# Differential attention on one core: one key tile in four of the long heads multiplied from high and low parts

**Trace summary.** The page is one execution under the profiler, slowest core; times in us unless marked ns, Lnnn a source line. Parts: engine busy times, 40 slices in busy tenths (PEclk is TensorE's granted clock), DMA queues, the critical chain, the costliest instruction groups (busy, mean ns, idle before and its releaser), DMA issues. The chain is left out here.

```text
span 3303.5 us, 50996 instructions
## 1 busy us (share of the span) xinstructions
PE 3235.2 (98%) x19052; PEld 2542.8 (77%) x19052; DVE 2013.7 (61%) x4622; ACT 1329.1 (40%) x2170; POOL 1083.1 (33%) x491
## 2 busy tenths in 40 slices
PE   8999999999999999999999997999999999999998
PEld 6888888887888888888877775666666667888887
DVE  3322312225676667666758788888888668556654
ACT  3111111114344334433423336677777665223421
POOL 3322313243333333333333334555555442000000
PEclk9999999999999999999999999999999999999999
DMA  6545445466454444544448985121221368667561
GB/s 227 188 160 190 156 155 188 159 199 221 132 196 145 160 165 143 199 141 134 139 151 281 332 259 158 61 77 39 83 77 39 115 210 300 227 209 249 175 217 70
DMA packets 319014, 555.63 MB, mean 168 GB/s; under 512 B 35694, under 2 KB 115438, under 8 KB 318768
## 3 DMA queue, kind: packets, MB, share of 16 engines
q1 hardware_dynamic: 267296, 471.66, 43.6%
q10 hardware_dynamic: 51472, 80.71, 6.6%
HBM read 382.43 MB, written 169.82 MB: 167 GB/s over the span
## 5 line engine op out<-in xcount | busy, mean ns | idle before, releaser
L794 POOL TENSOR_TENSOR glaf_w_lo<-early_raw,glaf_w_hi 128x1024 fp32r<-128x1024 f32 x140 | 345.0, 2465 | 612.0 <-ACT glaf_w_hi L768 610.4
L823 PE MATMUL glaf_dense_acc<-h_hi,glaf_w_hi 128*128 128x512 f32 x1120 | 449.7, 401 | 1.4 <-POOL glaf_w_lo L794 0.9
L823 PE MATMUL glaf_dense_acc<-h_lo,glaf_w_hi 128*128 128x512 f32 x1120 | 438.2, 391 | 0.0
L823 PE MATMUL glaf_dense_acc<-h_hi,glaf_w_lo 128*128 128x512 f32 x1120 | 436.1, 390 | 0.0
L1890 DVE CUSTOM_DVE_ANT_0 front_p<-diff_s_ps,ahead_table 128x512 f32<-128x512 f32 x544 | 346.8, 686 | 57.6 <-PE diff_s_ps L1743 55.3
L566 POOL TENSOR_TENSOR proj_w_lo<-early_raw,proj_w_hi 128x1024 fp32r<-128x1024 f32 x84 | 202.8, 2414 | 477.3 <-DVE proj_w_hi L516 477.3
L1827 ACT ACTIVATE front_p<-front_p,diff_neg_max 128x2048 f32<-128x2048 f32 (+1 forms) x160 | 278.6, 1742 | 7.4 <-DVE diff_neg_max L1898 7.3
L1767 PE MATMUL diff_oT_ps<-diff_aT,diff_v 128*128 128x512 f32 x544 | 273.0, 603 | 6.9 <-ACT diff_aT L1820 6.9
L226 PE MATMUL proj_acc<-h_hi,proj_w_hi 128*128 128x512 f32 x672 | 263.3, 392 | 0.6 <-POOL proj_w_lo L566 0.6
L228 PE MATMUL proj_acc<-h_hi,proj_w_lo 128*128 128x512 f32 x672 | 262.0, 390 | 0.0
L227 PE MATMUL proj_acc<-h_lo,proj_w_hi 128*128 128x512 f32 x672 | 261.8, 390 | 0.0
(11 more groups left out here) (221 smaller groups left out, 7117.3 us busy)
## 6 DMA issues: line engine op xcount, KB each, us to landing
early_raw<-in_w_zg SPq DMA_DIRECT2D x180, 512.0 KB, 4.1
early_raw<-in_w_stream SPq DMA_DIRECT2D x80, 512.0 KB, 3.6
scratch_zg<-glaf_dense_out SPq DMA_DIRECT2D x140, 256.0 KB, 2.2
items_raw<-in_w_br SPq DMA_DIRECT2D x120, 256.0 KB, 2.8
merge_gate<-scratch_zg SPq DMA_DIRECT2D x120, 256.0 KB, 3.4
scratch_featT<-proj_out ACTq DMA_DIRECT2D x80, 256.0 KB, 2.3
items_br_hi<-scratch_item_hi SPq DMA_DIRECT2D x60, 256.0 KB, 5.6
items_br_lo<-scratch_item_lo SPq DMA_DIRECT2D x60, 256.0 KB, 6.6
```

Of the source, the lines that this page charges most:

```text
L794: pool.tensor_tensor(self.w_lo[:, s], self.raw[:, u % self.RAW], self.w_hi[:, s], ALU.subtract).then_inc(self.lo_split, 1)
L823: done = pe.matmul(self.acc[:, u % self.banks], a, x, start=i == 0, stop=i == self.PER - 1)
```

**Starting point.**

- median of 3 runs: 3306.93 us (3306.9 to 3307.99)
- the profiled execution: 3305.3 us, span 3303.5 us
- PE busy: 3235.2 us (98%)
- PE weight loads busy: 2542.8 us (77%)
- DVE busy: 2013.7 us (61%)
- ACT busy: 1329.1 us (40%)
- POOL busy: 1083.1 us (33%)
- mean granted TensorE clock: 0.994
- L1767, value products: busy, x544: 273.0 us
- L1890, bias and maximum: busy, x544: 346.8 us
- L1820, evacuation of transposes: busy, x272: 159.2 us

**Task.**

```python
def diff_attention(q, k, v, lam_params, g_norm, lambda_init):
    ...
    def block(inp):
        qblk, t0 = inp
        tq = t0.astype(jnp.float32) + jnp.arange(Q_BLOCK, dtype=jnp.float32)
        bias = -slopes[:, None, None] * jnp.abs(tq[:, None] - pos[None, :])
        s = jnp.einsum('ibhqd,ibhkd->ibhqk', qblk, kh) + bias
        p = jax.nn.softmax(s, axis=-1)
        a = p[0] - lam * p[1]
        return jnp.einsum('bhqk,bhkv->bhqv', a, vh)
    o = lax.map(block, (qb, starts))
    ...
    o = rmsnorm(o, g_norm) * (1.0 - lambda_init)
```

**Patch.** In the long heads, the third of the four key tiles that a turn handles (PARTED = 2) is multiplied with the values as three fp32r products of rounded high parts and low parts, in place of one fp32 product. ScalarE's evacuation writes the high part `aT_hi` in place of `aT`; VectorE writes the low part as the PSUM tile less `aT_hi`, between the bias of chunk 2 and that of chunk 3. Once in each long head, ScalarE and VectorE also split the values of these tiles into `v_hi` and `v_lo`. The low parts lie over memory of `v` and `aT`, at the same addresses as the tensors allocated next (`beneath`). In the cross-attention phase, two late turns of VectorE's part are added to its program.

```diff
+    def beneath(self, name, shape, dtype=FP32, side="left"):
+
+        with self.nc.sbuf_tensor(f"{self.phase}_{name}", shape, dtype, side=side) as under_the_next_one:
+            return under_the_next_one
...
@@ -1507,6 +1512,7 @@
         gla_stores = gla.stores
         m.allocated += [semaphore for semaphore, _ in gla_stores]
         HD, G, LAG, TMAX, KC, SLOTS = 64, 4, 5, max(SEQS), 512, 3
+        QUARTERS, PARTED = TMAX // KC, 2
 
         heads = [(sum(SEQS[:g]), T, h) for g, T in enumerate(SEQS) for h in range(H)]
         groups = [(n, first + c * CH) for n, (first, T, h) in enumerate(heads) for c in range(T // CH)]
@@ -1520,8 +1526,10 @@
         keys = [(n, c) for n, (_, T, _) in enumerate(heads) for c in range(T // KC)]
         k, q_high, q_low, table = ahead.k, ahead.q_high, ahead.q_low, ahead.table
         p = front.p
+        v_lo = m.beneath("v_lo", [P, 2, TMAX // P, P], FP32R)
         v = m.sb("v", [P, 2, TMAX // P, P])
         a = m.sb("a", [P, 2, G, TMAX])
+        aT_lo = m.beneath("aT_lo", [P, 2, G * P], FP32R)
         aT = m.sb("aT", [P, 2, G * P])
         lam_in = m.sb("lam_in", [P, 2, 2, HD])
         outT = m.sb("outT", [P, G * P])
@@ -1539,6 +1547,8 @@
         inverse = m.sb("inverse", [P, SLOTS])
         ratio = m.sb("ratio", [P, SLOTS])
         stat = m.sb("stat", [P, 4, G])
+        v_hi = m.sb("v_hi", [P, 2, QUARTERS, P], FP32R)
+        aT_hi = m.sb("aT_hi", [P, G * P], FP32R)
 
         s_ps = m.ps("s_ps", [P, 2, 2, KC])
         t_ps = m.ps("t_ps", [P, 2, G * P])
@@ -1562,6 +1572,8 @@
         far_done = m.sem("far_done")
         turned = m.sem("turned")
         aT_ready = m.sem("aT_ready")
+        aT_low = m.sem("aT_low")
+        v_high, v_low = m.sem("v_high"), m.sem("v_low")
         values_done = m.sem("values_done")
         outT_ready = m.sem("outT_ready")
         sq_ready = m.sem("sq_ready")
@@ -1611,6 +1623,26 @@
 
         LAST = TURNS + LAG + 1
         OWN = LAST - 3
+
+        def in_parts(t, c):
+            o = old_of(t)
+            return c == PARTED and o is not None and o.units == QUARTERS
+
+        part_units = [old_of(t).k0 + PARTED for t in range(TURNS + LAG) if in_parts(t, PARTED)]
+
+        def parts_until(unit):
+            return sum(u <= unit for u in part_units)
+
+        def splits_at(t):
+            for head in range(len(heads)):
+                if units[first_group[head]] == QUARTERS and t == G * first_group[head] + QUARTERS - 1:
+                    return head
+            return None
+
+        LONG = [head for head, (_, T, _) in enumerate(heads) if T == TMAX]
+
+        def in_quarters(buffer, head):
+            return buffer[:, head % 2].rearrange("p (q c) v -> p q c v", c=QUARTERS)[:, :, PARTED]
 
         def store(sp, g):
             head, t0 = groups[g]
@@ -1752,6 +1784,8 @@
                     pe.wait_ge(far_done, G * (o.g + 1))
                 if unit >= 2:
                     pe.wait_ge(aT_ready, unit - 1)
+                if unit - 2 in part_units:
+                    pe.wait_ge(aT_low, parts_until(unit - 2))
                 for j in range(G):
                     done = pe.transpose(t_ps[:, unit % 2, j * P:(j + 1) * P], a[:, o.g % 2, j, kt * P:(kt + 1) * P], ident[:, :])
                 done.then_inc(turned, 1)
@@ -1764,6 +1798,11 @@
                         pe.wait_ge(v_in[o.head % 2], (o.head // 2 + 1) * 16)
                     pe.wait_ge(outT_ready, o.g)
                 pe.wait_ge(aT_ready, unit + 1)
+                if unit in part_units:
+                    pe.wait_ge(v_low, LONG.index(o.head) + 1)
+                    pe.wait_ge(aT_low, parts_until(unit))
+                    product3(pe, oT_ps[:, :], v_hi[:, o.head % 2, o.quarter], v_lo[:, o.head % 2, kt], aT_hi[:, :], aT_lo[:, unit % 2], kt == 0, kt == o.nk - 1).then_inc(values_done, 1)
+                    return
                 pe.matmul(oT_ps[:, :], v[:, o.head % 2, kt], aT[:, unit % 2], start=kt == 0, stop=kt == o.nk - 1).then_inc(values_done, 1)
 
             def sum_squares(g):
@@ -1817,7 +1856,7 @@
             act.wait_ge(turned, unit + 1)
             if unit >= 2:
                 act.wait_ge(values_done, unit - 1)
-            act.activation(aT[:, unit % 2], t_ps[:, unit % 2], ACT.Copy).then_inc(aT_ready, 1)
+            act.activation(aT_hi[:, :] if unit in part_units else aT[:, unit % 2], t_ps[:, unit % 2], ACT.Copy).then_inc(aT_ready, 1)
 
         def act_turn(act, t):
             def exponentials(o, i):
@@ -1857,6 +1896,10 @@
                 evacuate(act, t, c)
             if closing(t - 1) is not None:
                 high_output(closing(t - 1))
+            if splits_at(t) is not None:
+                head = splits_at(t)
+                act.wait_ge(v_in[head % 2], (head // 2 + 1) * 16)
+                act.activation(v_hi[:, head % 2], in_quarters(v, head), ACT.Copy).then_inc(v_high, 1)
 
         @block.scalar
         def _(act):
@@ -1937,10 +1980,16 @@
                 dve.wait_ge(z_in[g % 2], 16 * (g // 2 + 1))
                 dve.tensor_tensor(y[:, :], y[:, :], z[:, g % 2], ALU.mult).then_inc(gated, 1)
 
+            def low_of_turned(unit):
+                dve.wait_ge(aT_ready, unit + 1)
+                dve.tensor_tensor(aT_lo[:, unit % 2], t_ps[:, unit % 2], aT_hi[:, :], ALU.subtract).then_inc(aT_low, 1)
+
             n, e = Turn(t), Turn(t - 1) if 1 <= t <= TURNS else None
             nu = n.units if n.live else 0
             for c in range(nu):
                 bias_max(n, c)
+                if in_parts(t, c):
+                    low_of_turned(old_of(t).k0 + c)
                 if c == 1 and closing(t) is not None:
                     normalise(closing(t))
                 if c == 1 and closing(t - 1) is not None:
@@ -1949,12 +1998,18 @@
                 normalise(closing(t))
             if nu < 2 and closing(t - 1) is not None:
                 scale_output(closing(t - 1))
+            if nu == 0 and in_parts(t, PARTED):
+                low_of_turned(old_of(t).k0 + PARTED)
             if n.live:
                 maximum(n)
             if t == 0:
                 mixing_weight()
             if e:
                 combine(e)
+            if splits_at(t) is not None:
+                head = splits_at(t)
+                dve.wait_ge(v_high, LONG.index(head) + 1)
+                dve.tensor_tensor(in_quarters(v_lo, head), in_quarters(v, head), v_hi[:, head % 2], ALU.subtract).then_inc(v_low, 1)
 
         @block.vector
         def _(dve):
@@ -2227,6 +2282,8 @@
             for n in range(N + BEHIND + 1):
                 if n < N:
                     maximum(n)
+                if n < 2:
+                    diff.dve_turn(dve, CLOSE + n)
                 if n == LAG - 1:
                     diff.dve_turn(dve, CLOSE + 2)
                 if 0 <= n - 1 < N:
```

**Forecast.** TensorE was taken to bound the long heads. Each four-turn group costs +1.6 - 4 x 0.2 = +0.8 us, 16 groups +13 us; splits and late turns add 1 to 3 us: +15 us, 3321 us, range 3304 to 3340.

**Outcome.** The edit cost 0.78% of the run time.

| | before | after |
|---|---|---|
| median | 3306.91 us (3306.58 to 3307.99, 4 runs) | 3332.44 us (3330.74 to 3335.86, 4 runs) |
| ratio, 95% interval | | 1.0078 [1.0065, 1.0091] |
| span of the profiled execution | 3303.5 us | 3331.2 us |
| granted TensorE clock | 0.994 | 0.993 |
| DVE busy | 2013.7 us | 2056.9 us |

The account below looks back on a forecast made before the run.

Parts of the forecast that it names:

- The main cause: Normalising turn: TensorE's third value product waits for the subtraction and starts near 2300.2 instead of 2298.61, 1.6 us late.
- The next turn inherits that; its own subtraction hides behind it: Turn after the normalising one: it takes over the 1.6 us late start, and its own subtraction adds no further delay.
- TensorE saves about 0.2 us a turn, 13 us over 64 turns: Long turns: three fp32r products (0.69 us) replace one fp32 product (0.91 us), saving TensorE 13 us in all.
- no stall, no slack: Ordinary turn: the subtraction ends near 2288.65, just before the product's former start at 2288.76, so TensorE does not wait.
- The prediction's last term: Long heads: the value splits and turns where the subtraction lands just late add 1 to 3 us.
- The strongest way to the other side: Long-head groups: VectorE's idle eighth absorbs the late start, the 13 us saving stays, 3294 us; faster by over 0.2%: 0.13.

**Why the prediction was right about the direction, and where its sum was off.**

I had forecast 3321 us, slower by 14; it took 3332.44 against 3306.91 us, ratio 1.0078 [1.0065, 1.0091], slower by 25.5. The measured time lies inside the range.

**The main cause, named rightly: once in every four turns TensorE stands still until VectorE has made the low part.** Once in every group of four turns VectorE normalises an older group's output between the bias of chunk 1 and that of chunk 2. The subtraction stands behind all that, TensorE's third value product waits for it, and TensorE works through its products in order. The prediction said 1.6 us of delay there; in the trace the product starts 1.71 us later than it could (TensorE idle for 1.54 of them), the three products give 0.19 us back (0.77 for 0.96), and with 0.05 us lost at its start the turn grew from 10.71 to 12.28 us. Fifteen such turns are 23.5 us; the stretch of long-head turns (16 to 78) grew by 21.9 (576.4 to 598.3 us), since the other turns gave a little back. With the change made in that turn alone, a quarter of its places, the kernel took 3326.35 us, 22.4 above the kernel before. With all the subtractions made but no product waiting for them it took 3309.71 us, ratio 1.0013 [1.0003, 1.0022].

**"The next turn inherits that; its own subtraction hides behind it": right, and the reason is worth more than the step.** The next turn is the one in which VectorE scales the output that it has normalised. From the first bias of the normalising turn to the end of the scaling turn's subtraction, 17.26 us, VectorE waits for another engine only once, for 0.27 us, and that second subtraction ends 0.09 us before the product is due. Had the delay of the first turn not been there, the second would have had one. Two runs show it. With the change left out of the normalising turn the kernel still took 3316.0 us, 12.1 above, because the product of the scaling turn now started 0.81 us late. With the subtraction put ahead of chunk 2's bias the product's delay fell from 1.71 to 0.90 us and one of 1.1 us appeared in the next turn, and the kernel took 3332.67 us, no better. So with both subtractions made, VectorE's chain of work over both turns is the limit, and an earlier place in the queue only moves the time in which TensorE stands still. With the normalising turn alone changed it is not: VectorE had 0.9 us to spare in the scaling turn and the kernel still lost 22.4 us, by the place of the one subtraction.

**"TensorE saves about 0.2 us a turn, 13 us over 64 turns": this term was mis-sized, and it is where the sum went wrong.** The saving measured in ordinary turns was 0.04 us. In the prediction's own terms, a group was to cost 1.6 less 0.8 us; it cost 1.57, in which the normalising turn's saving is already taken off, less 0.13. The saving went in three ways.

- The fp32 product was priced at 0.91 us, from a pair of products at the end of a normalising turn. There, the second follows the first by 0.96 us, because the first one's weights waited for ScalarE's copy; in the other turns it is 0.86. The Trainium skill's page FP8 and Floating Point Precision, section TensorE Precision Notes, says that a true fp32 product takes four passes through the array; the ratio of 0.86 us to the 0.23 us of one fp32r product (3.7) is near that. Three passes in place of four would leave a quarter of the 0.86 us, 0.2 us (an estimate from that page); 0.17 us (0.86 less 0.69) was the most that any run showed outside the normalising turn.
- The three products were priced at 0.69 us. They take that only when the operands are there early: with the low part replaced by the high part, which leaves VectorE's subtraction out, the three took 0.69 us outside the normalising turn and the first one's weights were loaded 0.24 us ahead. In the change the subtraction of an ordinary turn ends about 0.1 us before the product is due; its weights are loaded 0.03 us ahead, it starts 0.04 us late, and three products take 0.77 us. The Trainium skill's page TensorE: Matmul & The Clock Gate, section Step-by-step: what each phase is for, says that weight loads are pulled ahead of products in flight; the trace agrees where the operands are early (0.24 us ahead), and a load behind the kernel's wait for the low part, which stands ahead of load and product, came only 0.03 us ahead. I had read "no stall, no slack" from the trace and then counted the whole saving.
- In the normalising turns the saving was there, 0.19 us, but it only made good that the delay was larger than 1.6 us. By itself it is worth nothing there: with the short products and no subtraction these turns stayed at 10.71 us, because their first transposes wait for VectorE to combine the last block of `a` and started 2.41 us into the turn instead of 2.26.

Put together with measured terms: 15 x 1.57 us, less 43 x about 0.045 us, and 0.6 us by which the turn grew in which the first long head's values are split (VectorE's split takes 0.68 us, where I had estimated 1), are 22.2 us; 21.9 were measured. The prediction's last term, 1 to 3 us for the splits and for turns in which the subtraction lands late, was of the right size: 0.6 us, and 0.04 us for each of 43 late starts, are 2.3 us. Without the saving that did not come, my own 16 x 1.6 us of delay would have given about 26.

**The strongest way to the other side** was that the start would be absorbed within the group and 13 us of saving would stay (3294 us). The largest saving there was to have, with VectorE's part left out, was 4.3 us (ratio 0.9983 [0.9973, 0.9992]); and nothing absorbed the late start.

**What stays open.** The two profiled executions differ by 27.7 us, and 5.8 of them do not lie in turns 16 to 78. 1.8 lie in the last turns, where products of the same kind still wait for VectorE (2.4 us in four waits). 1.3 us lie ahead of any changed work and 1.3 in the merge; over the eight profiled executions the first of these stretches varied from 1971.5 to 1976.7 us and the merge from 560.7 to 562.3, so these two stretches tell nothing of the change. 1.2 us lie in the short heads (turns 0 to 15), where the mean granted clock from 1980 to 2050 us was 0.85 of full speed against 0.88 before. These turns took 55.8 to 56.0 us, at 0.85 to 0.86, in the four kernels that make the subtraction in the normalising turn, and 54.5 to 54.6 us, at 0.88 to 0.91, in the other four, though none changes work there; with one trace of each kernel, the cause stays open. The kernel with the change in ordinary turns only was 2.8 us slower by the medians with a long-head stretch 0.5 us shorter; its trace has 2.0 us more between turn 79 and the merge, and the cause of that is not known.

**What to carry to other kernels.**

Before giving a second engine a small piece of work that the bounding engine will wait for, find the turns in which the second engine does extra work, and follow its queue from the start of that turn to the point where it next has a gap. Mean busy shares hide this: VectorE was 87% busy, 93% with the added work, and the added work was nearly free (0.13%) as long as no product waited for it. A piece that lands "just in time" is already late, since the loads ahead of the product wait too (here that cost 0.12 of the 0.17 us to be saved in an ordinary turn); and a saving on the bounding engine counts only in the turns that this engine bounds.

**What the runs showed of the hardware.**

A product of 512 columns in fp32r followed its predecessor by 0.23 us when its weights had been loaded 0.24 us ahead, and was followed by the next one only after 0.31 us when it had itself started on an operand that had just become ready, its weights loaded 0.03 us ahead. The same 0.08 us shows at each first score product behind the transposes (0.31 us against 0.23). An fp32 product of that size took two instructions of 0.43 us each, and 0.52 to 0.53 us passed from the first to the second where its load had waited for ScalarE's copy.

VectorE's product of two 128x512 fp32 tiles in SBUF took 0.69 us by itself and 0.95 us where GpSimd's addition of SBUF tiles ran beside it for 0.4 us.
